# Order of the rounded and lower weight products on TensorE, in the dense tiles and the down passes of a decoder step

**Trace summary.** The page is one execution under the profiler, slowest core; times in us unless marked ns, Lnnn a source line. Parts: engine busy times, 40 slices in busy tenths (PEclk is TensorE's granted clock), DMA queues, the critical chain, the costliest instruction groups (busy, mean ns, idle before and its releaser), DMA issues.

```text
span 2395.5 us, 55726 instructions
## 1 busy us (share of the span) xinstructions
PE 2298.2 (96%) x16868; PEld 2201.3 (92%) x16868; DVE 1825.5 (76%) x3505; ACT 1372.4 (57%) x2523; POOL 291.4 (12%) x353
## 2 busy tenths in 40 slices
PE   8999999999999999999899999999899998999996
PEld 7999989999999999999899999999798987899995
DVE  7774598887766677778887888887687887777776
ACT  6445455556454356666657777775455553555553
POOL 0321000011010000000000000002511112211110
PEclk9999999999999999999999999999899998999998
DMA  6887544445555456665555555556698987777773
GB/s 218 294 290 252 170 133 154 137 162 185 187 181 188 141 168 189 187 187 180 178 178 196 190 185 191 185 190 219 219 294 285 299 292 253 235 251 246 249 257 128
DMA packets 155779, 498.22 MB, mean 208 GB/s; under 512 B 19665, under 2 KB 40497, under 8 KB 155449
## 3 DMA queue, kind: packets, MB, share of 16 engines
q1 hardware_dynamic: 133528, 425.39, 55.3%
q0 software_dynamic: 22176, 71.89, 7.8%
HBM read 472.10 MB, written 25.11 MB: 208 GB/s over the span
## 4 chain that ended last, share of the span: by engine, by line
PE 49%; DVE 5%; DMA 5%; issue 3%; POOL 2%; ACT 1%; DVEq 1%; PEld 0%; ACTq 0%; SPq 0%; POOLq 0%; PEldq 0%
PE ps L1946 14%; PE ps L299 9%; PE ps L296 9%; PE ps L295 9%; PE ps L1950 7%; DMA raw<-expert_v 4%; POOL gu L1559 1%; PE ps L1922 1%; DVE lo L283 1%; DMA u_spill<-ust 1%; ACT hi L278 1%; DVE scratch L1723 1%; DVE scratch L1726 1%; DVE chosen L1729 1%; DVE whl L1808 0%
## 5 line engine op out<-in xcount | busy, mean ns | idle before, releaser
L283 DVE TENSOR_TENSOR lo<-raw,hi 128x512 fp32r<-128x512 f32 x1504 | 1024.0, 695 | 381.5 <-ACT hi L278 325.3
L278 ACT CAST hi<-raw 128x512 fp32r<-128x512 f32 x1504 | 916.1, 618 | 561.9 <-PE ps L299 400.5
L295 PE MATMUL ps<-h_hi,hi 128*128 128x264 f32 (+1 forms) x3200 | 827.7, 287 | 4.1 <-DVE h_lo L872 2.4
L296 PE MATMUL ps<-h_lo,hi 128*128 128x264 f32 (+1 forms) x3200 | 825.0, 287 | 0.0
L295 PEld LDWEIGHTS ps<-h_hi,hi 128*128 128x128 f32 x3200 | 606.8, 190 | 12.0 <-issue 8.6
L296 PEld LDWEIGHTS ps<-h_lo,hi 128*128 128x128 f32 x3200 | 606.8, 190 | 0.4 <-issue 0.2
L299 PE MATMUL ps<-h_hi,lo 128*128 128x264 f32 (+1 forms) x3200 | 529.3, 287 | 31.7 <-DVE lo L283 31.6
L1946 PE MATMUL ps<-whl,hi 128*128 128x464 f32 x2048 | 526.5, 379 | 29.4 <-DVE whl L1808 20.8
L299 PEld LDWEIGHTS ps<-h_hi,lo 128*128 128x128 f32 x3200 | 447.6, 190 | 36.8 <-DVE lo L283 36.4
L1946 PEld LDWEIGHTS ps<-whl,hi 128*128 128x128 f32 x2048 | 352.0, 192 | 58.8 <-issue 25.6
L1950 PEld LDWEIGHTS ps<-whl,lo 128*128 128x128 f32 x2048 | 310.9, 192 | 23.1
(11 more groups left out here) (279 smaller groups left out, 2099.9 us busy)
## 6 DMA issues: line engine op xcount, KB each, us to landing
raw<-u_tiles SPq DMA_DIRECT2D x256, 512.0 KB, 3.7
raw<-expert_v SPq DMA_DIRECT2D x256, 512.0 KB, 5.4
raw<-weights SPq DMA_DIRECT2D x240, 512.0 KB, 3.5
u_spill<-ust POOLq DMA_DIRECT2D x128, 132.0 KB, 2.9
urg<-u_spill SPq DMA_DIRECT2D x32, 464.0 KB, 6.3
qb<-q_spill POOLq DMA_DIRECT2D x8, 512.0 KB, 5.8
x<-xT SPq DMA_DIRECT2D x4, 560.0 KB, 6.8
kvT<-qkv SPq DMA_DIRECT2D x1, 2240.0 KB, 12.5
```

What stands on the lines that cost most here:

```text
L278: nc.scalar.copy(hi[k % SPLIT][:], raw_quarter(k)).then_inc(hi_done, 1)
L283: nc.vector.tensor_tensor(lo[k % SPLIT][:], raw_quarter(k), hi[k % SPLIT][:].bitcast(F32), ALU.subtract).then_inc(lo_done, 1)
L295: pe.matmul(out, a, rhs[0][:, first + j, 0:n], start=start and j == 0, stop=False)
L296: pe.matmul(out, a, rhs[1][:, first + j, 0:n], start=False, stop=False)
```

**Starting point.**

| what | value |
|---|---|
| time, median of 3 runs | 2393.34 us (2386.61 to 2393.74) |
| the profiled execution's own time, its span | 2397.1 us, 2395.5 us |
| PE busy | 2298.2 us (96%), 16868 matmuls |
| DVE busy, ACT busy | 1825.5 us (76%), 1372.4 us (57%) |
| dense matmuls L295, L296, L299 (most of them) | 3200 of each, mean 287 ns for each of the three lines |
| down passes, L1946 (464 columns), L1950 (232 columns) | 2048 of each, 526.5 and 312.7 us |
| PE idle before L1946, ended by `whl` of DVE | 20.8 us in 21 waits, the longest 11.3 us |
| PE busy from 1800 to 2000 us (pass 0) | 194.6 of 200 us, granted clock 1.00 |
| chain that ended last | PE 49%, DVE 5%, DMA 5% |

**Reference program.**

```python
proj = jnp.einsum('btd,dc->btc', h, w_in)            # and likewise the branch, output and query products
...
act = jax.nn.gelu(jnp.einsum('cd,chkd->chk', hc, expert_u[idx]))
return jnp.einsum('chk,chkd->cd', gate * act, expert_v[idx])   # 128 * 128 experts, 16 chosen for each of 8 heads
```

**Change tried.** In all tiles but those that follow a part still being made (they keep the order by quarters), and in the down passes, TensorE now runs the `hi` products of two quarters in a row and then the `lo` products of both. The count in `mm_done` is still made once for each quarter, behind its `lo` products. The number of matmuls, their operands and the order on ScalarE and VectorE are as before.

```diff
+    def half_products(pe, q0, k, out, rhs, first, n, start, stop):
+        for r in range(2):
+            pe.wait_ge(hi_done, q0 + k + r + 2 * RAW + 1)
+            for j in range(QT):
+                a, col = hi[(k + r) % SPLIT][:, j], first + QT * r + j
+                pe.matmul(out, a, rhs[0][:, col, 0:n], start=start and r == 0 and j == 0, stop=False)
+                pe.matmul(out, a, rhs[1][:, col, 0:n], start=False, stop=False)
+        for r in range(2):
+            pe.wait_ge(lo_done, q0 + k + r + 2 * RAW + 1)
+            for j in range(QT):
+                m = pe.matmul(out, lo[(k + r) % SPLIT][:, j], rhs[0][:, first + QT * r + j, 0:n], start=False,
+                              stop=stop and r == 1 and j == QT - 1)
+            m.then_inc(mm_done, 1)
+
     def pe_tile(pe, i, b, rhs, n, bank=None):
-        for r in range(4):
-            quarter_products(pe, 8 * i, 4 * b + r, ps[:, b if bank is None else bank, 0:n], rhs, QT * r, n,
-                             r == 0, r == 3)
+        for s in range(2):
+            half_products(pe, 8 * i, 4 * b + 2 * s, ps[:, b if bank is None else bank, 0:n], rhs, HALF * s, n,
+                          s == 0, s == 1)
...
                     pe.wait_ge(tile_free[c], i + 1)
-                    for r in range(4):
-                        quarter_products(pe, 8 * i, 4 * c + r, ps[:, c, 0:LIVE], h2, QT * r, LIVE, r == 0, r == 3)
-                        if 4 * c + r in G_AT:
+                    for s in range(2):
+                        half_products(pe, 8 * i, 4 * c + 2 * s, ps[:, c, 0:LIVE], h2, HALF * s, LIVE, s == 0, s == 1)
+                        if s == 0:
                             group(2 * p + c, c)
...
                 for r in range(2):
                     pe.wait_ge(hi_done, 2 * C0 + 2 * c + r + 2 * RAW + 1)
-                    a, b = hi[(2 * k + r) % SPLIT], lo[(2 * k + r) % SPLIT]
+                    a = hi[(2 * k + r) % SPLIT]
                     for j in range(QT):
...
                         pe.matmul(ps[:, bank(QT * r + j), 0:2 * TD], a[:, j], whl[k % 2][:].rearrange("p a n -> p (a n)"),
                                   start=start, stop=False, skip_group_check=True)
+                for r in range(2):
+                    b = lo[(2 * k + r) % SPLIT]
                     pe.wait_ge(lo_done, 2 * C0 + 2 * c + r + 2 * RAW + 1)
                     for j in range(QT):
```

**Outcome.** New time over old: 1.0059, so slower.

The changed kernel took 2405.8 us (median of 6 runs, 2402.5 to 2411.1) against 2393.2 us (6 runs, 2386.6 to 2395.8): 12.6 us slower, a ratio of 1.0059 with a 95% interval of 1.0042 to 1.0076 (the two medians alone give 1.0053). The profiled execution took 2411.1 us, with a span of 2409.4 us.

The account below looks back on a forecast made before the run. The prediction took TensorE as nearly always busy where the change acts, with only its waits to gain. Late whl behind rows +19, times_up +7 and saved lo waits -4 gave +22 us, 2415 us, range 2388 to 2435 us.

Parts of the forecast that it names:

- No switch cost on TensorE between rounded and lower products: On TensorE, switching between hi and lo costs nothing: dense lines share a 287 ns mean, down-pass wide and narrow matmuls are in proportion.
- The chain that moved: Down passes: even quarter released 0.85 us later, delaying ScalarE's rounding, then VectorE's lo, gathered row and whl, 0.3 us late.
- 64 rows at 0.3 us, +19 us: Down passes: whl comes 0.3 us late behind each of 64 gathered rows, adding 19 us in all.
- The group read for the prediction: Down-pass rows before the change: lo starts at 1899.49, whl ends at 1901.69, 0.80 us ahead of the chunk's end.
- times_up in pass 0, +7 us: Pass 0: times_up, often one chunk earlier, pushes VectorE further, 0.25 us for each of some 30, 7 us.
- 4 us saved on the waits for `lo` in the dense tiles: TensorE's waits for lo, 31.6 us in 20: the even quarter's lo is needed later, saving 4 us.

**Why the prediction was right in its mechanism and too large in its terms.**

The main cause of the measured outcome, +12.6 us, is the later release of each even quarter in the down passes: it makes some 10 of the 12.6 us. With the order of TensorE left as it was and only the count that frees the even quarter made 0.85 us later, the kernel took 2401.2 us against 2390.9 us, a ratio of 1.0042 (1.0027 to 1.0057). The new order in the down passes alone gave 1.0046 (1.0029 to 1.0064), or 9.7 us. The dense tiles add the other 2.5 us (ratio 1.0013, 1.0000 to 1.0026). The forecast was slower, 2415 us, +22 us.

- **No switch cost on TensorE between rounded and lower products: right.** The prediction took it from equal means, 287 ns, which alone do not tell what a matmul costs. The distances do: the median of two dense quarters is 2.93 us before and after, and the three chunks of a group of four in pass 1 that meet no wait take 2.57 us in both orders. The Trainium skill, in "TensorE: Matmul & The Clock Gate", section "Back-to-back issue gap", gives an isolated gap of N / 2.4 + 2.5 ns, which for 464 columns is an estimate of 196 ns. The same section of the Trainium skill has about 131 ns for 512 columns in a sustained stream. The trace shows 0.211 us for 464 columns (0.845 us from start to start for four), more than either, and the measured figure decides.

- **The chain that moved: right.** The prediction said that ScalarE rounds the next quarter on the release, that VectorE then makes its lower part, adds the gathered row (1.28 us) and only then makes the next chunk's `whl`, and that this comes 0.3 us late. In the changed kernel the 30 chunks of pass 1 behind such a row (chunks 136 to 252) took 2.80 to 3.36 us, 2.94 us on average, where 2.57 us is a chunk without a wait: 0.37 us. With the row moved ahead of the second lower part, so that it no longer stood between the late release and `whl`, all 30 took 2.57 us, and the kernel with the new order in the down passes took 2378.5 us instead of 2402.7. The Trainium skill, in "PSUM — Partial Sum Buffer", section "Engine vs sequencer instructions", calls VectorE's queue strictly first in, first out; by that rule, `whl`, whose input is long there, still waits behind the row. The trace agrees: VectorE's part of `whl` begins at 2114.47, as the row ends (2114.55), though ScalarE's part of it was done at 2112.86.

- **64 rows at 0.3 us, +19 us: the step that failed.** The size per row was right, but it was counted as if the kernel before lost nothing there. It did. In pass 1, 12 of the 30 chunks behind a row already took over 2.7 us, by up to 0.86 us too long, because the weights came late by DMA and the same chain was then late: ahead of each of the 12, ScalarE had waited 1.03 to 1.70 us for them. The mean of the 30 was 2.76 us. The change turned an irregular wait of 0.20 us on average into a regular one of 0.37 us. The net is 0.175 us for a row, 5.3 us in 30 groups, where 9 us stood in the sum. In pass 0, from chunk 18 to chunk 111, the net was 251.0 - 248.9 = 2.1 us, which is not resolved: the kernel with the down passes of before and only the dense tiles changed took 252.8 us there. The group read for the prediction was one of those in time, with 0.80 us to spare, and the page's row of 20.8 us of waits for `whl` should have asked whether all were so.

- **times_up in pass 0, +7 us: too large.** The chunk behind it, every fourth in pass 0, took 2.71 us on average with the change and 2.58 us before, 0.14 us and not 0.25, for 24 chunks 3.3 us. The chunks behind the rows took 2.81 us there with the change and 2.88 us before, but this difference is not resolved either: with the down passes of before and the dense tiles changed they took 3.04 us.

- **4 us saved on the waits for `lo` in the dense tiles: wrong.** The new order there alone took 2395.5 us against 2393.05. These waits did shrink, from 31.6 us in 20 to 25.1 us in 23, yet nothing came of it. In the routing stage (848 to 1211 us before, 843 to 1208 us in the kernel with the dense tiles changed) they went from 25.5 to 19.9 us, while the granted clock of the stage went from 0.98 to 0.96 in these two traces; over all runs it averaged 0.983 in both kernels. Where the time went is open: the loss of 2.5 us is hardly more than its interval, and no run took one stage of it by itself.

- **What the pass boundary adds was not in the forecast.** Between the passes VectorE empties the banks. With the row moved, the first chunk behind it took 8.74 us with the new order, 7.38 us with the late release alone and 6.52 us with neither, and with the row in its old place 8.74, 7.19 and 6.94 us: 0.3 to 0.9 us from the release and 1.4 to 1.6 us from the order. How much of the order's part is the clock is not separated: in that chunk the granted clock stood at 0.50 for 6.2 us with the new order and the row moved, and for 3.4 us in the other two; 2.8 us more of it cost at most 1.4 us (an estimate, half of it).

- **What the traces leave open.** Chunk by chunk the down passes are 6 us longer in the changed kernel's trace, where the new order in them alone cost 9.7 us by the medians: 5.4 us in chunks 136 to 254, 2.1 us in chunks 18 to 111 and 1.8 us at the pass boundary, less 3.1 us in chunk 17, which took 16.3 us before and 13.2 us with the change, for a reason that no run shows. The rest of the 9.7 us is not located.

A single pair of traces would have misled here. It shows 8.5 us of the loss ahead of the down passes and 5.8 us in them. The kernels with one part changed, in five rounds, put it the other way: 2.5 and 9.7 us. One DMA near 85 us landed 3.0 us later in the changed kernel's profiled execution, and in a kernel with the same dense order it landed earlier than before. More weighty, in the changed kernel's profiled execution the granted clock stood at 0.50 for 54.6 us ahead of the down passes, and for 37.5 us in that of the kernel before, which alone can make up to 8.6 us (an estimate: half of the difference).

**What to carry to other kernels.**

When products are regrouped, list for each buffer when it is freed, and follow the engine that waits for it through everything that stands behind it in its program order: a release 0.85 us later cost 10 us here without one instruction more. Before pricing such a shift, look at many periods of the loop: one group in time says nothing of those that are late already, and only the difference counts. An operation that nobody waits for belongs where the engine has slack, ahead of a part whose input comes late and not between that part and the one that TensorE needs next; moving it so brought 20 us here.

**What was not expected of the hardware.**

- The larger effect was in the kernel before: with VectorE's added row and product moved between the two lower parts, and nothing else changed, it took 2373.2 us, a ratio of 0.9917 (0.9902 to 0.9932). The waits of ScalarE for the weights' DMA in pass 1 went from 17.5 us in 15 to 2.6 us in 5, although the same bytes were moved.
- Waits of some 0.3 us in front of a chunk hardly appear as idle time of TensorE, because the ends of its pipelined matmuls cover them: eight wide products are listed with 1.85 us, and the next product starts 1.69 us after the first of them. Between 1730 and 2000 us the waits for `whl` are listed as 1.5 us in 3 in the changed kernel and as 5.3 us in 11 before, though the chunks there were not faster.
- After 2.85 us without work at the pass boundary (the new order in the down passes, the row moved) TensorE ran at a granted clock of 0.50, 1.2 GHz, from 2008 to 2014.5 us, and four wide products took 1.89 us from the first start to the last end instead of 1.01.
